# Two transformer-like blocks on one core: the gated recurrence's decay computed in per-feature pieces on ScalarE, and its products placed around a quarter tile

## The edit

The multiply by `sp_z` on VectorE goes. The Tanh and the Exp read the gate `r_fm` directly, 8 pieces of 128x256 each, every piece with its own per-partition scale (`sp_s` is half of `sp_z`, `sp_s2` its negative); the Tanh comes first, and the Exp then overwrites `r_fm`. The wait for the sigmoids moves to ScalarE (which made them) and, on VectorE, behind the first low half of `lru(d)`. On PE the products of a direction are split into chunks 0 to 3 and 4 to 7, and the first quarter (k = 0, 6 matmuls) of the tile behind them, 12 or 16, is put between the two.

```diff
--- before.py
+++ after.py
@@ -200,7 +200,6 @@
         lru_w_in = sem("lru_weights_in")
         lru_mm = sem("lru_products")
         lru_sig = sem("lru_sigmoids")
-        lru_y = sem("lru_exponents")
         lru_ta = sem("lru_decay_and_root")
         lru_ix = sem("lru_gated_input")
         lru_scan = sem("lru_scans")
@@ -706,8 +705,8 @@
             for i in range(1, 8):
                 feature_tile(pe, i, i // 2, i % 2, act_hi, act_lo)
 
-            def lru_products(d):
-                for c in range(NC):
+            def lru_products(d, chunks):
+                for c in chunks:
                     n = d * NC + c
                     if n >= 4:
                         pe.wait_ge(lru_sig, 2 * (n - 3))
@@ -717,13 +716,15 @@
                     last.then_inc(lru_mm, 1)
 
             for i in range(8, 20):
-                token_tile(pe, i, i // 2, i % 2, act_hi, act_lo)
-                if i == 11:
+                before = (12, LRU_AFTER + 1).index(i) if i in (12, LRU_AFTER + 1) else None
+                if before == 0:
                     pe.wait_ge(conv_ready, 1)
                     pe.wait_ge(lru_w_in, 32)
-                    lru_products(0)
-                if i == LRU_AFTER:
-                    lru_products(1)
+                if before is not None:
+                    lru_products(before, range(4))
+                    token_tile(pe, i, i // 2, i % 2, act_hi, act_lo, k1=1)
+                    lru_products(before, range(4, NC))
+                token_tile(pe, i, i // 2, i % 2, act_hi, act_lo, k0=0 if before is None else 1)
             for i in range(20, FILL_FROM):
                 feature_tile(pe, i, i // 2, i % 2, act_hi, act_lo)
             at = [4 * FILL_FROM]
@@ -870,11 +871,18 @@
 
             def decay(d):
 
-                act.wait_ge(lru_y, d + 1)
-                own.done(nc.scalar.activation(r_fm, y_fm, ACT.Exp, scale=-1.0))
+                act.wait_ge(lru_sig, 16 * (d + 1))
+                act.wait_ge(lru_sp, 3)
+                for c in range(NC):
+                    last = nc.scalar.activation(y_fm[:, c, :], r_fm[:, c, :], ACT.Tanh,
+                                                scale=sp_s[:, d * NC + c:d * NC + c + 1])
+                own.done(last)
                 highs(1)
                 own.wait()
-                own.done(nc.scalar.activation(y_fm, y_fm, ACT.Tanh, scale=0.5))
+                for c in range(NC):
+                    last = nc.scalar.activation(r_fm[:, c, :], r_fm[:, c, :], ACT.Exp,
+                                                scale=sp_s2[:, d * NC + c:d * NC + c + 1])
+                own.done(last)
                 if d == 0:
                     act.wait_ge(lam_in, 1)
                     nc.scalar.activation(lam_x, lam_s, ACT.Exp).then_inc(lam_e, 1)
@@ -1020,6 +1028,9 @@
             own.wait()
 
             own.done(dve.scalar_tensor_tensor(sp_z, sp_p, 16.0, sp_z, ALU.mult, ALU.add))
+            own.wait()
+            own.done(dve.tensor_scalar(sp_s, sp_z, 0.5, None, ALU.mult))
+            dve.tensor_scalar(sp_s2, sp_z, -1.0, None, ALU.mult).then_inc(lru_sp, 1)
 
 
             lows(4)
@@ -1099,13 +1110,9 @@
                 own.wait()
                 dve.nop().then_inc(roped, 1)
 
-            def lru_begin(d):
-                dve.wait_ge(lru_sig, 16 * (d + 1))
-                dve.tensor_tensor(y_fm, r_fm, bc(sp_z[:, d * NC:(d + 1) * NC], [P, NC, SEQ]), ALU.mult)\
-                    .then_inc(lru_y, 1)
-
             def lru(d, late):
                 lows(1)
+                dve.wait_ge(lru_sig, 16 * (d + 1))
                 if d == 0:
                     dve.tensor_tensor(i_fm, i_fm, xr, ALU.mult).then_inc(lru_ix, 1)
                     qk_sum(d)
@@ -1132,11 +1139,10 @@
                                                   ALU.mult, ALU.add)
                 last.then_inc(lru_scan, 1)
 
-            lru_begin(0)
             lru(0, 0)
             lows(2)
             qk_scale(0)
-            qk_rope(0, lambda: lru_begin(1))
+            qk_rope(0, lambda: lows(0))
             dve.wait_ge(lam_e, 1)
             own.done(dve.scalar_tensor_tensor(neg_lam, lam_x[:, 1:2], -LAM_INIT, lam_x[:, 0:1], ALU.add,
                                               ALU.subtract))
```

## The program it belongs to

```python
def rg_lru(x, w_a, b_a, w_i, b_i, lam_param, reverse):
    r = sigmoid(block_diag_linear(x, w_a, b_a))      # 8 blocks of 128 x 128
    i = sigmoid(block_diag_linear(x, w_i, b_i))
    log_a = -8.0 * r * softplus(-lam_param)          # lam_param: one value per feature
    a = exp(log_a)
    u = sqrt(-expm1(2.0 * log_a)) * (i * x)
    h[t] = a[t] * h[t-1] + u[t]                      # associative scan over the tokens
h_fwd = rg_lru(xr, ..., False); h_bwd = rg_lru(xr, ..., True)
y_lru = (h_fwd + h_bwd) * gelu(lru_g)
```

## Baseline

| what | value |
|---|---|
| median of 3 runs | 1173.64 us (1172.91 to 1174.78) |
| the profiled execution, time | 1175.09 us |
| its span in the profile | 1173.3 us |
| PE busy | 1134.7 us (97%) |
| VectorE busy | 742.2 us (63%) |
| ScalarE busy | 657.7 us (56%) |
| mean granted TensorE clock | 0.992 of full speed |

### Profiler output for the unedited kernel

The page is one execution under the profiler, slowest core; times in us unless marked ns, Lnnn a source line. Parts: engine busy times, 40 slices in busy tenths (PEclk is TensorE's granted clock), DMA queues, the critical chain, the costliest instruction groups (busy, mean ns, idle before and its releaser), DMA issues.

```text
span 1173.3 us, 18879 instructions
## 1 busy us (share of the span) xinstructions
PE 1134.7 (97%) x7741; PEld 986.1 (84%) x7741; DVE 742.2 (63%) x1060; ACT 657.7 (56%) x1096; POOL 49.7 (4%) x59
## 2 busy tenths in 40 slices
PE   8999999999999999999999999999998999999997
PEld 8987799998988887685867878899987888899995
DVE  5758988676899842312276657546696657455686
ACT  5568757744667841222245668556636648556553
POOL 1000000000001100000000000000010000000010
PEclk9999999999999999999998999999999999999999
DMA  9862452455489999999985454344444554435331
GB/s 342 295 213 75 140 180 74 143 180 175 162 275 298 351 379 340 387 387 387 387 327 186 153 166 143 123 154 171 135 156 163 177 179 144 145 108 216 121 132 54
DMA packets 118694, 244.19 MB, mean 208 GB/s; under 512 B 5281, under 2 KB 7489, under 8 KB 117712
## 3 DMA queue, kind: packets, MB, share of 16 engines
q1 hardware_dynamic: 113392, 228.96, 56.2%
q0 software_dynamic: 4160, 11.93, 2.9%
q10 hardware_dynamic: 1056, 2.10, 0.5%
HBM read 237.48 MB, written 9.44 MB: 210 GB/s over the span
## 4 chain that ended last, share of the span: by engine, by line
PE 71%; DVE 15%; ACT 5%; DMA 5%; issue 3%; SPq 0%; POOL 0%; DVEq 0%; POOLq 0%; ACTq 0%
PE psum L624 29%; PE psum L548 12%; DVE weights_low L424 5%; PE psum L1371 4%; PE psum L563 4%; PE psum L1381 4%; PE psum L2497 2%; PE psum L1422 2%; PE psum L2514 2%; PE psum L2434 1%; PE psum L2485 1%; DMA arena<-in_w_expert_gate 1%; DMA pair_rows<-pairs 1%; ACT weights_high L415 1%; DVE arena L3053 1%
## 5 line engine op out<-in xcount | busy, mean ns | idle before, releaser
L424 DVE TENSOR_TENSOR weights_low<-weights_raw,weights_high 128x1024 fp32r<-128x1024 f32 (+1 forms) x276 | 332.5, 1235 | 143.4 <-ACT weights_high L415 132.3
L415 ACT ACTIVATE weights_high<-weights_raw 128x1024 fp32r<-128x1024 f32 (+1 forms) x276 | 285.3, 1055 | 172.3 <-PE psum L624 67.2
L624 PE MATMUL psum<-act_high,weights_high 128*128 128x256 f32 x928 | 270.1, 291 | 3.0 <-ACT arena L2534 1.7
L624 PE MATMUL psum<-act_high,weights_low 128*128 128x256 f32 x928 | 262.2, 283 | 0.0
L624 PE MATMUL psum<-act_low,weights_high 128*128 128x256 f32 x928 | 262.0, 282 | 0.0
L624 PEld LDWEIGHTS psum<-act_high,weights_high 128*128 128x128 f32 x928 | 177.3, 191 | 9.2 <-issue 4.8
L624 PEld LDWEIGHTS psum<-act_high,weights_low 128*128 128x128 f32 x928 | 177.6, 191 | 0.6 <-issue 0.5
L624 PEld LDWEIGHTS psum<-act_low,weights_high 128*128 128x128 f32 x928 | 177.4, 191 | 0.0
L548 PE MATMUL psum<-weights_high,act_high 128*128 128x512 f32 (+1 forms) x320 | 127.9, 400 | 4.0 <-DVE weights_low L424 4.0
L548 PE MATMUL psum<-weights_high,act_low 128*128 128x512 f32 (+1 forms) x320 | 124.6, 389 | 0.0
L548 PE MATMUL psum<-weights_low,act_high 128*128 128x512 f32 (+1 forms) x320 | 124.6, 389 | 0.0
(11 more groups left out here) (481 smaller groups left out, 2131.3 us busy)
## 6 DMA issues: line engine op xcount, KB each, us to landing
weights_raw<-in_w_in SPq DMA_DIRECT2D x51, 1024.0 KB, 5.1
weights_raw<-in_w_merge SPq DMA_DIRECT2D x32, 1024.0 KB, 5.1
weights_raw<-in_w_expert_gate SPq DMA_DIRECT2D x20, 1024.0 KB, 8.2
weights_raw<-in_w_expert_up SPq DMA_DIRECT2D x20, 1024.0 KB, 5.4
arena<-in_w_expert_down SPq DMA_DIRECT2D x18, 1024.0 KB, 12.5
weights_raw<-in_w_expert_down SPq DMA_DIRECT2D x14, 1024.0 KB, 11.6
weights_raw<-in_w_out SPq DMA_DIRECT2D x12, 1024.0 KB, 5.0
arena<-in_w_expert_gate SPq DMA_DIRECT2D x12, 1024.0 KB, 11.4
```

What stands on the lines that cost most here:

```text
L415: nc.scalar.activation(hi_tile(i)[:, half_at(part, n)], raw_tile(i, n)[:, cols], ACT.Copy)\
L424: dve.tensor_tensor(lo_tile(i)[:, half_at(part, n)], raw_tile(i, n)[:, cols], hi_tile(i)[:, half_at(part, n)].bitcast(f32), ALU.subtract). ...
L624: last = pe.matmul(pair(g)[:, s * SEQ:(s + 1) * SEQ], b[:, k * 512 + s * P:k * 512 + (s + 1) * P], a[:, 4 * h + k, :], start=(h == 0 and k ...
```

## On the chip

The kernel needs nearly the same time, 0.26% more.

The changed kernel takes 1176.91 us (median of 16 runs, 1175.73 to 1178.47), the kernel before 1173.74 us beside it (16 runs, 1172.91 to 1176.26). The ratio is 1.0026, 95% interval 1.0019 to 1.0033: slower by about 3.1 us. The forecast was 1176.1 us, 2.5 us slower, with a range of 1172.9 to 1178.3. The profiled execution of the changed kernel took 1176.51 us with a span of 1174.7 us, against 1175.09 and 1173.3 us before. The kernel before was 1.4 us above its median in that execution, the changed one was not; so the two spans differ by less than the medians do, and I compare positions inside the stretch around the change.

The account below looks back on a forecast made before the run. VectorE's order, joined by ScalarE's longer chain, was taken to set the keys' turning at 165.81 us. The first direction's 2.2 us delay became 2.5 us in the second; added to the 1173.64 us median: 1176.1 us, range 1172.9 to 1178.3.

Parts of the forecast that it names:

- What bounds the kernel: Around the change, mostly VectorE's order sets the end until PE turns the keys at 165.81 us; gain or cost shows there.
- The gap in the products: PE, between product groups: the quarter tile makes the rest 0.87 us earlier per direction, lost again waiting for low parts.
- The pieces: ScalarE's Tanh and Exp: 0.39 us per piece, a pass 3.12 us, 1.30 more than before, four times.
- the sum's own form: Shift of low part 38 and all behind it: 2.5 + 32 (s - 0.39) us for piece pitch s.
- The table load and the drain: ScalarE: a table load puts 1.41 us in the path; the skill's drain of about 1380 ns would make the shift 3.9.
- First direction: ScalarE's Tanh starts at 90.97 and Sqrt at 102.00 us, making VectorE's order late by 2.2 us.
- Second direction: ScalarE's Tanh starts at 125.01 us and high part 38 ends at 139.02, making VectorE's low part 38 2.5 us late.
- The sum: Whole kernel: 2.5 us slower, 1173.64 + 2.5 = 1176.1 us.
- Cheap pieces: Rival at the 32 Tanh and Exp pieces: fixed part vanishes, shift -2.7 us, 1170.9 us; chance 0.20.
- Dear pieces: Rival on ScalarE: pieces without overlap give 5.7 us, 1179.3; joint chance with a drain 0.13.
- Absorbed: Rival at 470 to 600 us: expert weights arrive at their own pace, hiding the shift, 1173.7 to 1175 us; chance 0.12.

Follow-up runs that it names:

- the two with GpSimd: Kernel before with i * x on GpSimd, 1177.06 us; the same with grouped products and the second direction's multiply put earlier, 1175.39 us.
- e1_group_only: Kernel before with only the products of each direction in two groups around the quarter tile: 1174.80 us, ratio 1.0005.
- e3_whole_passes: Changed kernel with Tanh and Exp each one 128x2048 instruction with a constant scale, leaving out the per-feature scale: 1170.99 us, ratio 0.9971.
- e5_pieces_first: Changed kernel with pieces in the first direction only, the second having the VectorE multiply and whole activations again: 1175.75 us, ratio 1.0021.
- e4_pe_kept_busy: Changed kernel with 9 and 14 small fp32 products in PE's idle time around tile 14: 1177.17 us, ratio 1.0026.
- e11_kept_busy_again: Changed kernel with the 9 and 14 small products in PE's idle time, run once more: 1176.53 us, ratio 1.0024.
- the last group: Runs timed together that include the changed kernel once more, unaltered, against the kernel before: 1176.47 against 1173.68 us, ratio 1.0022.
- the kept-busy pair: Changed kernel with small products in PE's idle time, and the changed kernel itself, side by side: 1176.53 against 1176.47 us.
- e9_reordered: Changed kernel with pieces in the second direction only, multiply in the first, and VectorE's order changed at two places: 1171.77 us, ratio 0.9984.

## Afterwards

### Why the prediction was right, point by point

**What bounds the kernel.** Right. The position of the keys' turning is what the stretch is worth; it moved with VectorE's and ScalarE's orders in every run, in the two with GpSimd by what its products did to VectorE's.

**The gap in the products.** Right in both halves: the two waits are gone, and the time is given back at the low parts (e1_group_only, keys at 165.79 us). In the changed kernel the second group of the second direction starts where the quarter ends, and the first matmul behind each group is 0.58 us long, as priced.

**The pieces.** 0.40 us measured against 0.39 taken. By the sum's own form, 2.5 + 32 x 0.01, that is 0.3 us more, or 2.8. e3_whole_passes confirms the form at its other end: -2.7 us by the sum with passes of 1.82 us, and 1170.99 us against 1173.85 measured, -2.9 (-2.8 from the first product to the keys).

**The table load and the drain.** The load of the changed kernel starts at 95.07 us, 0.02 behind the high part, and the Exp at 96.37: 1.30 us. No drain of 1.4 us is there. By the rule of the Trainium skill, "ScalarE: Activation LUTs", section "What ACT_TABLE_LOAD costs", the shift would have been 3.9 us, an estimate. The 3.45 us at the keys come near that number, but what was missing in the forecast was the low clock and not a drain.

**First direction.** Forecast: Sqrt at 102.00, L1120's successor in the changed code at 103.9, a shift of 2.2 us. Measured 102.03 and 103.98, and at the keys 2.15 to 2.3 us in e5_pieces_first. That the Sqrt came within 0.03 us is partly luck, as two errors cancel. The Tanh started at 90.71 us and not at 90.97: without a load it starts ahead of the squares' end (88.90 + 2.03 = 90.93), so an overlap had to be taken off the place of the load, and 0.1 us was added. And the chain from there to the Sqrt took 11.32 us and not 11.03: 0.16 us in the two passes, 0.12 in the high part and the load between them (2.47 us against 0.94 + 1.41). The same pair of errors stands in the second direction, where the chain from the Tanh to high part 38 took 13.26 us and not 12.97. One placing was wrong without harm: low parts 30 and 31 both belong to tile 15, and tile 14, which needs low parts 28 and 29, was not late (its wait ends at 102.03 us, 101.86 before). The whole 2.2 us fell on tile 15, where the forecast had its wait of over 2 us.

**Second direction.** Here a term was missing. I took the sigmoids' start as 114.93 + 2.2 = 117.1 us; it was 118.22. I had let PE follow VectorE with the same 2.2 us and not asked what a PE that stands idle for 1.66 and 2.40 us does next: it ran tile 15 at half clock. High part 38 ended 1.0 us later than forecast for that, and low part 38 started at 140.09 instead of 139.06. From there on the sequence was unbroken, as forecast: keys at 169.35 instead of 168.3. Without the low clock, in e4_pe_kept_busy and e11_kept_busy_again, the keys come 2.4 us later than before, counted from the first product; with it 3.3 to 3.45 us in the changed kernel's two profiles. So without the low clock the sum's 2.5 us held, if with the help of the two errors that cancel, and the term that it lacked is worth about 1.0 us.

**The sum.** Forecast 2.5 us, measured 3.1 to 3.2 by the medians, 2.8 in the last group (1176.47 against 1173.68). The size of this difference can't be split further: at the keys the change costs 3.3 to 3.45 us with the low clock and 2.4 without, and the times are the same in both cases. That the forecast of the time is off by only 0.6 us is thus in part luck: the missing microsecond at the keys is not to be found in the medians.

**The rivals.** Cheap pieces: refuted, 0.40 us each. Dear pieces: refuted. Absorbed: not as forecast, since the interval of the change starts at 0.19% slower. Whether part of the 3.45 us at the keys is made up on the way, as the kept-busy pair hints, is open. The chance of 0.46 for slower by over 0.2% fell on the right side by the median, just; the interval reaches down to 0.19%.

### What to carry to other kernels

Moving an operation from a busy engine to a less busy one is priced at the waits between them, not by their shares: here VectorE was freed of 4.4 us, of which the first 2.2 lay in its idle time, and ScalarE got 5.5 us in the very chain that VectorE then waits for. Count instructions as well as elements: eight pieces of a 128x2048 activation with a per-partition scale took 3.2 us instead of 1.8 for one instruction with a constant scale. And before moving work to another engine, look for idle time of the same engine and for an order in which the late result is asked for last; VectorE's reordering in e9_reordered took no instruction away and was worth 1.8 us at the keys.

### What the runs showed of the hardware

- A ScalarE activation of 128x256 in SBUF with a per-partition scale takes 0.40 us in a row of eight; the sigmoids of the same size from PSUM take 0.36.
- A per-partition operand made an activation of 128x256 from PSUM 0.09 us longer (0.48 against 0.39).
- Tanh ran behind Sigmoid (and the squares) without a table load; the load came ahead of the Exp, 1.30 us with the step to it. The Trainium skill, "ScalarE: Activation LUTs", section "Table sets: the hidden batching unit", lists tanh in the set of sigmoid; the trace agrees.
- Behind idle times of 1.66 (or 0.61) and 2.40 us PE was granted half of its clock (1.2 of 2.4 GHz) for some 3 us in three profiles, and full clock in a fourth with the same idle times. It also fell to half behind single idle times of 2.36 us (e9_reordered), 4.11 and 5.16 us (the two runs with GpSimd). With small products in the waits it kept the full clock twice.
- VectorE products with two SBUF inputs stood still while GpSimd's product ran: 5.63 us instead of 1.22, and 6.70 instead of 2.29.
